# Sliding-window attention: 32 blocks written as one sequence, with the output products moved on TensorE

### What does this kernel compute?

```python
def swa_sink_attention(x, k_band, v_band, g_norm, w_q, g_q, sinks, w_o):
    nb = s // BLOCK                                    # 8 blocks of 128
    q = (rms_norm(x, g_norm) @ w_q).reshape(b, s, N_Q_HEADS, HEAD_DIM)
    q = rms_norm(q, g_q).reshape(b, nb, BLOCK, N_KV_HEADS, Q_PER_KV, HEAD_DIM)
    logits = jnp.einsum("bntkgd,bnskd->bnkgts", q, k_band) * (HEAD_DIM ** -0.5)
    logits = jnp.where(mask, logits + bias, -jnp.inf)  # window, and a slope per head
    m = jnp.maximum(jnp.max(logits, axis=-1, keepdims=True), sink)
    p = jnp.exp(logits - m)
    denom = jnp.sum(p, axis=-1, keepdims=True) + jnp.exp(sink - m)
    o = jnp.einsum("bnkgts,bnskd->bntkgd", p / denom, v_band)
    return o.reshape(b, s, N_Q_HEADS * HEAD_DIM) @ w_o
```

### What was edited?

The loop over groups is written out on every engine, so that the 32 blocks are one sequence with no break between groups: the next group's keys, biases and first queries are prepared in the last blocks of the group before, the biases on ScalarE instead of VectorE and with two buffers. `pT_hi` and `pT_lo` get two buffers, and the reading of `o` stands a block later (block n-3 instead of n-2), as do the output pieces. TensorE's order in a block of groups 1 to 3 becomes: query transposes, probability transposes of block n-1 (which now also wait for `pT_lo` of block n-2), next logits, two output pieces, values of block n-2. On VectorE a block becomes: `lg`, maximum, `pT_lo` of n-2, `o_lo` of n-3, first output piece added, inverse of the sums, second output piece added.

```diff
@@ step_outs
-    o = (2 * n + 4) % (2 * KT)
+    o = (2 * n + 2) % (2 * KT)
@@ buffers
-        pT_hi = sb("pT_hi", [P, 2, QPK * P], F32R)
-        pT_lo = sb("pT_lo", [P, 2, QPK * P], F32R)
+        pT_hi = sb("pT_hi", [P, 2, 2, QPK * P], F32R)
+        pT_lo = sb("pT_lo", [P, 2, 2, QPK * P], F32R)
+        bias_j = [bias_0, sb("bias_1", [P, QPK, 2, P], F32)]
@@ ScalarE
+            def core(j):
                 for n in range(NCH):
-                    old = n >= 2 or (n == 1 and not first)
-                    if old:
+                    block, more = NCH * j + n, j + 1 < NKV
+                    if block >= 2:
                         p_upper((n - 2) % NCH)
+                    if block >= 3:
+                        o_upper((n - 3) % NCH)
-                    if n + 1 < NCH:
+                    if n + 1 < NCH or more:
                         q_copy(2)
-                    if n + 2 < NCH:
-                        q_upper(j, n + 2)
                     act.wait_ge(negm_done, blk.now(1))
...
-                    if old:
-                        o_upper((n - 2) % NCH)
+                    if n + 2 < NCH or more:
+                        q_upper((block + 2) // NCH, (block + 2) % NCH)
...
+                    if more:
+                        if n == 3:
+                            biases(j + 1)
                         if n == 6:
+                            k_twice(j + 1)
+                        if n == 7:
+                            keys_upper()
@@ VectorE
                     dve.wait_ge(lg_full, blk.now(1))
-                    if n >= 2 or not first:
+                    if block >= 2:
                         dve.wait_ge(pT_full, blk.now(-1))
...
                     nc.vector.tensor_tensor(sink_arg, negm, sinks, ALU.add).then_inc(negm_done, 1)
-                    if old:
+                    if block >= 2:
                         p_lower((n - 2) % NCH)
-                    if not first or n >= 6:
-                        add_step_outs(n, (0, 1) if n else (1,))
+                    if block >= 3:
+                        o_lower((n - 3) % NCH)
+                    outs_now = j > 0 or n == 7
+                    if outs_now:
+                        add_step_outs(n, (0,))
                     dve.wait_ge(exp_done, blk.now(1))
                     link(nc.vector.tensor_tensor(small[:, 4, 8:12], sums, sink_exp, ALU.add))
                     nc.vector.reciprocal(small[:, 4 + n % 2, 16:20], small[:, 4, 8:12]).then_inc(den_done, 1)
-                    if old:
-                        o_lower((n - 2) % NCH)
+                    if outs_now:
+                        add_step_outs(n, (1,))
+                    if more and n == 7:
+                        keys_lower()
                     blk.add()
@@ TensorE
-            def p_transpose(m):
+            def p_transpose(m, prior=True):
 
                 pe.wait_ge(p_done, blk.now())
+                if prior:
+                    pe.wait_ge(pT_ready, blk.now(-1))
...
+            def core(j):
                 for n in range(NCH):
-                    if n + 1 < NCH:
+                    block, more = NCH * j + n, j + 1 < NKV
+                    last = n == NCH - 1
+                    if more or not last:
                         q_transpose(2)
-                    if (n and not first) or n >= 6:
+                    if last and more:
+                        pe.wait_ge(lg_done, blk.now(1))
+                        keys_transpose()
+                    if j == 0 and not last:
+                        logits(n + 1, 2)
+                    if block:
+                        p_transpose((n - 1) % NCH, block > 1)
+                    if j and not last:
+                        logits(n + 1, 2)
+                    if j or last:
                         step_out(n, 0)
-                    if not first or n >= 6:
                         step_out(n, 1)
-                    if n + 1 < NCH:
-                        logits(n + 1, 2)
-                    if n >= 2 or (n == 1 and not first):
-                        weighted((n - 2) % NCH, not first or n > 2)
-                    if n:
-                        p_transpose(n - 1)
+                    if block >= 2:
+                        weighted((n - 2) % NCH, 0, block > 2)
+                    if last and more:
+                        pe.wait_ge(kT_ready, grp.now())
+                        logits(0, 2)
                     blk.add()
```

More of the change, by code:

```diff
@@ L241, in build @@
         q2 = sb("q2", [P, QPK, 2, HD], F32R)
-        bias_j = sb("bias_j", [P, QPK, 2, P], F32)
+        bias_0 = sb("bias_0", [P, QPK, 2, P], F32)
         dist = sb("dist", [P, 2, P], F32)
@@ L657, in probabilities @@
                                         .broadcast_to([P, QPK, P * (2 - b0)]), ALU.mult).then_inc(p_done, 1)
[L659 to L662, removed]
+            def core(j):
                 for n in range(NCH):
-                    if n + 2 < NCH:
-                        q_lower(j, n + 2, 3)
+                    ahead = NCH * j + n + 2
+                    if ahead < NKV * NCH:
+                        q_lower(ahead // NCH, ahead % NCH, 3)
                     probabilities(n)
[L667 to L676, removed]
-                    blk.add()
[L679 to L684, removed]
+                    if n in (0, 2):
+                        v_lower(j, n // 2)
+                    if j == 0 and n == 2:
+                        split(1)
+                    if j and n == 5:
+                        split(0)
+                    if j and n == 7:
+                        split(1)
+                    blk.add()
+            q_lower(0, 0, 1)
+            q_lower(0, 1, 2)
+            for j in range(NKV):
+                core(j)
             for k in range(1, KT):
@@ L1129, in q_copy, with p_upper, o_upper @@
                                      ACT.Copy).then_inc(qT_done, 1)
-            def p_upper(m):
+            def p_upper(m, off=0):
                 st = slice(1 if m == 0 else 0, 2)
-                act.wait_ge(pT_full, blk.now(-1))
-                nc.scalar.activation(pT_hi[:, st, :], banks[:, 2 + st.start:4, :],
+                act.wait_ge(pT_full, blk.now(off - 1))
+                nc.scalar.activation(pT_hi[:, m % 2, st, :], banks[:, 2 + st.start:4, :],
                                      ACT.Copy).then_inc(pT_hi_done, 1)
-            def o_upper(m):
-                act.wait_ge(o_full, blk.now(-1))
+            def o_upper(m, off=0):
+                act.wait_ge(o_full, blk.now(off - 2))
                 o_ps = banks[:, 7, :].rearrange("p (m e t) -> p m e t", m=2, e=2)
@@ L1149, in v_upper, with keys_upper @@
                                      ACT.Copy).then_inc(vd_hi_done, 1)
[L1151 to L1156, removed]
+            def keys_upper():
                 act.wait_ge(kT_full, grp.add())
@@ L1159, in core, with biases @@
                                      scale=small[:, 5, 0:1]).then_inc(kT_hi_done, 1)
[L1160 to L1166, removed]
+            def biases(j):
+                for h in range(QPK):
+                    last = nc.scalar.activation(bias_j[j % 2][:, h, :, :], dist[:, :, :], ACT.Copy,
+                                                scale=slopes[:, j * QPK + h:j * QPK + h + 1])
+                last.then_inc(bias_done, 1)
+            def core(j):
                 for n in range(NCH):
-                    old = n >= 2 or (n == 1 and not first)
-                    if old:
+                    block, more = NCH * j + n, j + 1 < NKV
+                    if block >= 2:
                         p_upper((n - 2) % NCH)
-                    if n + 1 < NCH:
+                    if block >= 3:
+                        o_upper((n - 3) % NCH)
+                    if n + 1 < NCH or more:
                         q_copy(2)
-                    if n + 2 < NCH:
-                        q_upper(j, n + 2)
                     act.wait_ge(negm_done, blk.now(1))
@@ L1180, in core @@
                     nc.scalar.activation(small[:, 7, 4:8], small[:, 6, 4:8], ACT.Exp).then_inc(exp_done, 1)
-                    if old:
-                        o_upper((n - 2) % NCH)
-                    if n == 1:
-                        v_upper(j, 1)
-                    if first and n == 2:
+                    if n + 2 < NCH or more:
+                        q_upper((block + 2) // NCH, (block + 2) % NCH)
+                    if n in (0, 2):
+                        v_upper(j, n // 2)
+                    if j == 0 and n == 2:
                         split(1)
-                    if not first:
-                        if n < 6:
+                    if j:
+                        if n < 7:
                             o_outs.add()
-                        if n == 4:
+                        if n == 5:
                             act.wait_ge(out_full[1], o_outs.now(-1))
                             split(0)
-                        if n == 6:
-                            act.wait_ge(out_full[1], o_outs.now())
```

(122 more changed lines are left out.)

### What does the profiler show before the change?

One profiled execution on the slowest core, in us unless ns is written; L12 is line 12 of the kernel. 1 busy time (PEld: TensorE's weight loads), 2 busy tenths in 40 slices (PEclk: granted clock), 3 DMA queues, 4 the chain that ended last, 5 costly groups with the idle time before them and its releaser, 6 DMA issues.

```text
span 2093.5 us, 29024 instructions
## 1 busy us (share of the span) xinstructions
PE 2005.1 (96%) x9968; PEld 1694.9 (81%) x9968; DVE 1400.6 (67%) x2050; ACT 909.2 (43%) x1560; POOL 407.5 (19%) x285
## 2 busy tenths in 40 slices
PE   7999899999999999999998789879899999999999
PEld 7988678788888888888998677757788888888887
DVE  5366568888887854444553777879887887853433
ACT  6233335444444443333313677746444444433332
POOL 0000001432333200001111444422333333200000
PEclk9999899999999999999999999999999999999999
DMA  4111232122221254333120000012222221254533
GB/s 165 41 51 40 71 123 98 73 89 80 80 93 68 105 219 177 131 140 111 32 69 31 11 21 10 10 61 81 81 81 79 88 92 60 110 221 150 189 139 113
DMA packets 44719, 192.96 MB, mean 92 GB/s; under 512 B 4336, under 2 KB 4464, under 8 KB 32368
## 3 DMA queue, kind: packets, MB, share of 16 engines
q1 hardware_dynamic: 44656, 192.12, 25.2%
HBM read 156.45 MB, written 35.65 MB: 92 GB/s over the span
## 4 chain that ended last, share of the span: by engine, by line
PE 84%; DVE 11%; ACT 2%; issue 2%; DMA 0%; POOL 0%; DVEq 0%; SPq 0%; ACTq 0%; POOLq 0%
PE banks L1933 28%; PE banks L1935 27%; PE banks L1934 27%; DVE lg L1847 2%; DVE t_lo L1461 1%; DVE pT_lo L1796 1%; DVE t_sum L1653 1%; DVE t_sum L1451 1%; ACT o_hi L1142 1%; DVE o_lo L1804 1%; DVE fw_lo L1443 1%; DVE small L1854 0%; DVE xT L1543 0%; DVE fw_lo L1504 0%; PE banks L2301 0%
## 5 line engine op out<-in xcount | busy, mean ns | idle before, releaser
L1933 PE MATMUL banks<-t_hi,fw_hi 128*128 128x512 f32 x1760 | 688.5, 391 | 12.7 <-issue 11.1
L1935 PE MATMUL banks<-t_hi,fw_lo 128*128 128x512 f32 x1760 | 686.1, 390 | 0.0
L1934 PE MATMUL banks<-t_lo,fw_hi 128*128 128x512 f32 x1728 | 674.0, 390 | 0.0
L1933 PEld LDWEIGHTS banks<-t_hi,fw_hi 128*128 128x128 f32 x1760 | 331.4, 188 | 86.5 <-issue 14.4
L1935 PEld LDWEIGHTS banks<-t_hi,fw_lo 128*128 128x128 f32 x1760 | 331.4, 188 | 69.1
L1934 PEld LDWEIGHTS banks<-t_lo,fw_hi 128*128 128x128 f32 x1728 | 325.2, 188 | 67.7 <-issue 0.5
L1599 DVE TENSOR_TENSOR fw_lo<-raw,fw_hi 128x512 fp32r<-128x512 f32 x120 | 84.4, 705 | 189.2 <-ACT fw_hi L979 189.2
L580 POOL TENSOR_TENSOR nrm<-raw 128x512 f32<-128x512 f32 x40 | 53.6, 1340 | 753.9 <-DVE fw_lo L1504 439.6
L932 ACT ACTIVATE xT<-xT,par 128x1024 f32<-128x1024 f32 x88 | 109.3, 1245 | 161.5 <-DVE xT L1530 119.0
L979 ACT ACTIVATE fw_hi<-raw 128x512 fp32r<-128x512 f32 x120 | 75.6, 631 | 210.6 <-PE banks L1935 210.6
L1543 DVE SCALAR_TENSOR_TENSOR xT<-xT,par 128x1023 f32<-128x1023 f32 x88 | 151.3, 1720 | 0.0
(11 more groups left out here) (184 smaller groups left out, 3647.0 us busy)
## 6 DMA issues: line engine op xcount, KB each, us to landing
raw<-in_w_f_in SPq DMA_DIRECT2D x44, 1024.0 KB, 4.8
raw<-in_w_f_out SPq DMA_DIRECT2D x44, 1024.0 KB, 4.8
c_scratch<-xT SPq DMA_DIRECT2D x44, 512.0 KB, 2.6
c_raw<-c_scratch SPq DMA_DIRECT2D x44, 512.0 KB, 5.6
w_raw<-in_w_ao SPq DMA_DIRECT2D x16, 512.0 KB, 3.4
x_scratch<-xT SPq DMA_DIRECT2D x4, 2048.0 KB, 7.4
xT<-x_scratch SPq DMA_DIRECT2D x4, 2048.0 KB, 12.9
xT<-in_x_t SPq DMA_DIRECT2D x16, 256.0 KB, 7.1
```

The costliest lines, as they stand in the source:

```text
L1933: nc.tensor.matmul(out, w_h, m_h, start=start, stop=False, **kw)
L1934: nc.tensor.matmul(out, w_h, m_l, start=False, stop=False, **kw)
L1935: return nc.tensor.matmul(out, w_l, m_h, start=False, stop=stop, **kw)
```

### How fast was the old version?

| What | Value |
|---|---|
| Time, median of 3 runs | 2092.54 us (2092.04 to 2097.11) |
| The profiled execution: its time, its span | 2095.45 us, 2093.5 us |
| TensorE, VectorE, ScalarE, GpSimd busy | 96%, 67%, 43%, 19% of the span |
| Lower key part (`kT_lo`, line 1828) begins, groups 0 to 3 | 1136.33, 1198.55, 1259.62, 1319.83 us |
| In 1200 to 1220 us of the span: TensorE, VectorE, ScalarE, GpSimd busy, granted clock | 18.18, 16.00, 14.09, 8.78 us, 1.00 |
| In 1140 to 1160 us: the same | 12.34, 10.64, 14.46, 9.72 us, 0.66 |
| TensorE's longest waits in 1080 to 1320 us | 14.0 us for `pT_lo` (line 1796), 10.7 us for the read of the logits (line 1847) |

### What was expected?

The prediction took a closed ring between TensorE and VectorE to bound the changed blocks: 36 us lost in three groups, 10 back in the first, 4 for the end, 4 for the clock, sum +34, so 2127 us, range 2108 to 2150.

### What happened to the run time?

Change in run time: +2.6%.

| | Before | After |
|---|---|---|
| Time, median | 2092.86 us (4 runs) | 2147.97 us (4 runs, 2147.2 to 2150.23) |
| Ratio | | 1.0261, 95% interval 1.0243 to 1.0279 |
| Span of the profiled execution | 2093.5 us | 2148.5 us |
| TensorE, VectorE, ScalarE, GpSimd busy | 96%, 67%, 43%, 19% | 94%, 65%, 43%, 19% |

What follows compares the result with a forecast made beforehand.

Steps and rivals of the forecast that it cites:

- The ring of 8.9 us a block: Blocks with output products: TensorE and VectorE wait for each other in a closed chain, 8.4 us plus 0.5 us handovers and drain.
- Two groups, put at 73 us each: Groups with output products: 8 blocks of 8.9 us plus 2 us for making keys, 73 us instead of 61.07 us.
- 10 us back in the first group: First group, without output products: runs closer once the break between groups is gone, some 10 of its 62 us back.
- 4 us for the end: End of the block sequence: one more pair of output pieces costs about 4 us.
- 4 us for the clock: TensorE's longer idle stretches: the clock may fall a little, for which 4 us are added.
- The other side: Ring not closed, TensorE the limit at 6.4 us a block in one unbroken sequence, about 2064 us; chance of faster 0.07.

### Why was the prediction right, and which term was too small?

The main cause is the one forecast. On TensorE the output products were put behind the probability transposes and the next logits; those transposes wait for VectorE's lower part of the probabilities, and VectorE adds the output products of a block before it reads the next logits. So each block is one closed ring through both engines. In the kernel after, TensorE waited 54.5 us for that lower part in 23 blocks, and VectorE 92.5 us for output products, where the kernel before has 14.2 and 4.1 us. With nothing but the output products put in front of the transposes again, the kernel took 2061.8 us: 86 us less than the 2148.0 us of the changed kernel, and 33 us less than the kernel before it, which took 2094.6 us beside these runs. With nothing but the output products moved behind the next logits in the kernel before, it took 2153.2 us.

Point by point:

- **The ring of 8.9 us a block** (read of the logits and lower part 3.23, transposes 0.80, logits 0.95, products 2.78, add 0.64, handovers 0.5): right in its links and its size. When repeated query transposes filled TensorE's idle stretch and the clock read 1.00, the block that was followed took 8.81 us. Two groups, put at 73 us each, took 72.6 us each. In part that close figure is luck: six of a group's eight blocks took 8.3 to 9.1 us, 8.6 on average, the one in which the next group's keys are made 10.7, and one 10.2 us, because a VectorE instruction in it was held up for 1.4 us beside a GpSimd subtraction, which the sum did not have.
- **10 us back in the first group**, which has no output products: near, 8.5 us (62.22 to 53.69 us).
- **4 us for the end**, which has one more pair of output pieces: somewhat small, about 6 us by an estimate. From the start of group 3 to the end the kernel with the filled idle stretch took 18.2 us more than the kernel before, of which a group's loss is some 12 us.
- **4 us for the clock**: the term that was mis-sized, about 21 us in truth. The prediction saw that TensorE would idle over 2 us in each block, and took the fall of the clock for a small thing. In the changed kernel the granted clock read 0.83 and 0.91 in successive 20 us stretches of group 1; in a block with a 2.23 us wait the eight transposes took 1.59 us and the logits 1.75 us, about twice their 0.80 and 0.95 us, and the granted clock over the transposes was 0.50, the lower level (1.2 GHz, not 2.4). They stand on the ring, so that block took 10.30 us. In other blocks with waits as long the transposes kept their 0.82 us. With the same gap filled by repeated query transposes, which only add work, the clock read 1.00 and the kernel took 2126.6 us, 21 us less. Without this term the forecast of 2127 us would have been 2123 us, and that run measured 2126.6 us. Of the 21 us by which the forecast fell short of the measured 2148.0 us, the clock makes 17 (21 instead of 4); the rest lies in the first group and the end.
- **The other side**, an unbroken sequence bound by TensorE at 6.4 us a block and about 2064 us, is what the kernel becomes once the ring is open: with the output products ahead of the transposes, four of a group's eight blocks took 6.26 to 6.43 us, a group 53.1 us, and the kernel 2061.8 us. The rest of the change is thus worth 33 us against the kernel before.

The Trainium skill's page "TensorE: Matmul & The Clock Gate", section "What's actually happening", says that the engine's clock is throttled by default and that activity releases it; this trace agrees in that doubled transposes (1.59 us against 0.80) came behind waits of TensorE, though not behind every one, and work in the wait undid it (0.82 us).

The ring can be cut at either end. With TensorE's order kept and VectorE's two adds moved behind its next read of the logits, the kernel took 2102.2 us. That is 40 us more than with the output products put in front. Most blocks there took 6.85 to 8.8 us; VectorE's waits for the attention output, whose products stand behind the output products on TensorE (17.9 us in 14 times), point at a second, longer chain, which no run cut.

### What carries over to other kernels?

Before moving work on one engine, follow the semaphores once around: if A's products stand behind something that waits for B, and B must use the products before it starts the next round, the block costs the sum around the ring, however idle both engines are (here 8.8 us at the full clock, where TensorE's own work is 6.3 us by the rows). Put work that waits for nobody in front of the wait, not behind it. And where work on the ring follows TensorE's idle stretches, count them twice, once as waiting and once for the slower clock that can stand behind them (here some 21 us).

### What was not expected of the hardware?

TensorE doing more work made the kernel faster: 16 transposes added in each of 23 blocks took 21 us off the time. The granted clock then stayed at 1.00 from 1200 to 1320 us, where it had been 0.83 to 0.91 from 1220 to 1320 us.

In one block of the kernel after, 12.58 us long, a VectorE instruction on four elements a partition took 1.55 us instead of 0.17 us, and ended 0.03 us after a GpSimd subtraction that had begun at 1330.25 (timelines of VectorE and of GpSimd):

```profile
1331.07 1.55 DVE L1847 TENSOR_SCALAR small<-small 128x4 f32<-128x4 f32 x1
```
```profile
1330.25 2.34 POOL L649 TENSOR_TENSOR w_lo<-w_raw,w_hi 128x1024 fp32r<-128x1024 f32 x1
```

The same instruction took 1.56 us at 1252.58 and 1.52 us at 1411.90, and each time ended within 0.03 us of the end of such a GpSimd subtraction. It stands on the ring, ahead of `pT_lo`: TensorE's waits for `pT_lo` in these three blocks were its longest, 3.58 to 3.62 us, against 3.23 us at most in the others.

The Trainium skill's page "GPSIMD Engine Reference", section "Specifications", says that GpSimd shares its SBUF interfaces with VectorE, with contention for VectorE's instructions in a 2-port mode or with two SBUF inputs. These rows agree that some instructions of VectorE wait, 1.4 us each here; this one has one SBUF input, and no run here shows in which mode it ran.
